# A decoder trunk on eight cores: attention blocks of a head in another order, outputs stored block by block

### What does this kernel compute?

```python
def block(args):                       # one block of 128 queries, all heads
    qi, bi = args
    ...
    sc = jnp.einsum('bthcd,bshcd->bhcts', qi, k).astype(jnp.float32) * scale
    sc = sc + bias[None, :, None]
    sc = jnp.where((dist >= 0)[None, None, None], sc, -jnp.inf)
    p = jax.nn.softmax(sc, axis=-1)
    w = p[:, :, 0] - lam * p[:, :, 1]  # two maps per head
    return jnp.einsum('bhts,bshe->bthe', w.astype(vh.dtype), vh)
...
o = _rmsnorm(o, subln_g, SUBLN_EPS) * (1.0 - lam_init)
y_b = o.reshape(b, s, B_V) * jax.nn.silu(z)
...
m = jax.nn.sigmoid(g_a) * (y_a @ w_branch_a[l]) + jax.nn.sigmoid(g_b) * (y_b @ w_branch_b[l])
```

### Which lines change?

The blocks of a head are taken in the order `ORDER`; every place that took the block number from the step now looks it up. Each block's output goes to a staging buffer of its own (four instead of two) and is stored by itself, 128 partitions of 512 bytes, into a DRAM layout by token block; the merge loads it from there, 4 KB per partition and block, and reads it with a stride. The ratio of the two maps' sums is computed by `tensor_scalar` with two per-partition scalars instead of `scalar_tensor_tensor`.

```diff
@@ -53,11 +53,10 @@
     c_dist = din("c_dist", [128, S])
     y = nc.dram_tensor("y", [S, D], F32, kind="ExternalOutput").ap()
     yaT = nc.dram_tensor("yaT", [D, S], BF16, kind="Internal").ap()
-    ybT = nc.dram_tensor("ybT", [D, S], BF16, kind="Internal").ap()
+    yb_d = nc.dram_tensor("yb_d", [NT, 128, D], BF16, kind="Internal").ap()
     sgT = [nc.dram_tensor("sgT%d" % i, [D, S], BF16, kind="Internal").ap() for i in range(2)]
     mT = nc.dram_tensor("mT", [D, S], BF16, kind="Internal").ap()
     yaTv = yaT.rearrange("(k p) t -> p k t", p=128)
-    ybTv = ybT.rearrange("(k p) t -> p k t", p=128)
     mTv = mT.rearrange("(k p) t -> p k t", p=128)
 
 
@@ -107,7 +106,7 @@
     wT = [at("wT%d" % i, [128, S], BF16, X + 57344 + 4096 * i) for i in range(2)]
     qT = at("qT", [128, 2, S], BF16, X + 65536)
     kT = [at("kT%d" % i, [128, 2, S], BF16, X + 73728 + 8192 * i) for i in range(2)]
-    ybst = [at("ybst%d" % i, [128, 2, 512], BF16, X + 90112 + 2048 * i) for i in range(2)]
+    ybst = [at("ybst%d" % i, [128, 256], BF16, X + 90112 + 512 * i) for i in range(4)]
     tz = [at("tz%d" % i, [128, 256], F32, X + 94208 + 1024 * i) for i in range(2)]
     zt = [at("zt%d" % i, [128, 256], F32, X + 96256 + 1024 * i) for i in range(2)]
     yn = [at("yn%d" % i, [128, 256], BF16, X + 98304 + 512 * i) for i in range(2)]
@@ -148,7 +147,7 @@
     scbB = at("scbB", [128, DC, 128], BF16, X + 94208)
     gate_bc = at("gate_bc", [128, D], F32, C)
     ya_s = [at("ya%d" % i, [128, DC, 512], BF16, X + 16384 * i) for i in range(NB)]
-    yb_s = [at("yb%d" % i, [128, DC, 512], BF16, RH + 16384 * i) for i in range(NB)]
+    yb_s = [at("yb%d" % i, [128, 4, DC, 128], BF16, RH + 16384 * i) for i in range(NB)]
     sg_s = [[at("sg%d_%d" % (f_, i), [128, 1024], BF16, X + 65536 + 2048 * (2 * f_ + i)) for i in range(2)] for f_ in range(2)]
     m0 = at("m0", [128, DC, 512], BF16, X + 73728)
     t1 = [at("t1_%d" % i, [128, 512], F32, X + 90112 + 2048 * i) for i in range(2)]
@@ -194,10 +193,14 @@
         return list(range(16 + 2 * s, 18 + 2 * s)) if s < NR else []
 
 
+    ORDER = [0, 5, 1, 9, 2, 13, 3, 15, 4, 14, 6, 11, 7, 10, 8, 12]
+    turn = {tt: i for i, tt in enumerate(ORDER)}
+
+
     piece = {}
     for R in range(NR):
         for c in range(2):
-            for b in range((R % NT) // 4 + 1):
+            for b in range(ORDER[R % NT] // 4 + 1):
                 piece[(R, c, b)] = len(piece)
     NP_ = len(piece)
     fill = {}
@@ -205,11 +208,11 @@
         if 0 <= s - 3 < NR:
             fill[("y", s - 3)] = len(fill)
         if 0 <= s - 1 < NR:
-            for b in range((s - 1) % NT // 8 + 1):
+            for b in range(ORDER[(s - 1) % NT] // 8 + 1):
                 fill[("w", s - 1, b)] = len(fill)
 
     def last_fill(R):
-        return fill[("w", R, R % NT // 8)]
+        return fill[("w", R, ORDER[R % NT] // 8)]
 
 
     jobs = []
@@ -279,7 +282,7 @@
         s_pl = sem("o_meansq_pool")
         s_rsl = sem("o_rstd")
         s_y = sem("yb_normed")
-        s_ybst = [sem("yb%d_stored" % i) for i in range(2)]
+        s_ybst = [sem("yb%d_stored" % i) for i in range(4)]
         s_wsp = sem("spatial_landed")
         s_wtri = sem("spatial_masked")
         s_wtr = sem("spatial_transposed")
@@ -413,15 +416,14 @@
                         sp.wait_ge(s_xs, tt - 1)
                     load_x(tt)
 
-                for gq in range(NB * H):
-                    h, tb = divmod(gq, NB)
-                    sp.wait_ge(s_tev, fill[("y", 4 * gq + 3)] + 1)
-                    sp.dma_start(out=ybT[h * 256:(h + 1) * 256, tb * 512:(tb + 1) * 512].rearrange("(e p) t -> p e t", p=128),
-                                 in_=ybst[gq % 2][:]).then_inc(s_ybst[gq % 2], 16)
-                    if gq in (NB * H - 3, NB * H - 2):
-                        for n_ in (0, 1) if gq == NB * H - 3 else (2, 3):
-                            sp.wait_ge(s_gfd, 4 * (n_ + 1))
-                            sp.dma_start(out=sgT[0][n_ * 128:(n_ + 1) * 128, :], in_=gst[n_ % 2][:]).then_inc(s_gst[n_ % 2], 16)
+                for R in range(NR):
+                    h, tt = R // NT, ORDER[R % NT]
+                    sp.wait_ge(s_tev, fill[("y", R)] + 1)
+                    sp.dma_start(out=yb_d[tt, :, h * 256:(h + 1) * 256], in_=ybst[R % 4][:]).then_inc(s_ybst[R % 4], 16)
+                    if R in (NR - 9, NR - 7, NR - 5, NR - 3):
+                        n_ = (R - NR + 9) // 2
+                        sp.wait_ge(s_gfd, 4 * (n_ + 1))
+                        sp.dma_start(out=sgT[0][n_ * 128:(n_ + 1) * 128, :], in_=gst[n_ % 2][:]).then_inc(s_gst[n_ % 2], 16)
 
                 sp.wait_ge(s_S, NP_)
                 sp.dma_start(out=wtmp[:], in_=w_sp.rearrange("g t s -> t g s")).then_inc(s_wsp, 16)
@@ -444,8 +446,8 @@
                     sp.wait_ge(s_gev, 4 * (n_ - 7))
                     f_, r_ = divmod(n_, DC)
                     sp.dma_start(out=sgT[f_][r_ * 128:(r_ + 1) * 128, :], in_=gst[n_ % 2][:]).then_inc(s_gst[n_ % 2], 16)
-                for i in range(2):
-                    sp.wait_ge(s_ybst[i], 16 * (NB * H // 2))
+                for i in range(4):
+                    sp.wait_ge(s_ybst[i], 16 * (NR // 4))
                 for tb in range(NB):
                     for jj in range(4):
                         q = 4 * tb + jj
@@ -453,7 +455,8 @@
                         sp.wait_ge(s_gev, 80 + q + 1)
                         sp.dma_start(out=sgT[1][r_ * 128:(r_ + 1) * 128, tb * 512:(tb + 1) * 512],
                                      in_=gstp[q % 8]).then_inc(s_gsp[q % 8], 16)
-                    sp.dma_start(out=yb_s[tb][:], in_=ybTv[:, :, tb * 512:(tb + 1) * 512]).then_inc(s_yl[tb], 16)
+                    sp.dma_start(out=yb_s[tb][:], in_=yb_d[4 * tb:4 * tb + 4].rearrange("r p (k t) -> p r k t", k=DC)
+                                 ).then_inc(s_yl[tb], 16)
                 for i in range(2):
                     sp.wait_ge(s_gst[i], 16 * 14)
 
@@ -523,7 +526,7 @@
                     kind, h, _z, tt = groups[n]
                     pool.wait_ge(s_zop, m + 1)
                     if h:
-                        pool.wait_ge(s_y, NT * (h - 1) + tt + 1)
+                        pool.wait_ge(s_y, NT * (h - 1) + turn[tt] + 1)
                     pool.tensor_tensor(out=gz[:, tt, :], in0=zt[m % 2][:], in1=G2h[:], op=ALU.mult).then_inc(s_gz, 1)
 
                 pool.wait_ge(s_lam, 5)
@@ -672,7 +675,7 @@
                                 nq += 1
 
                 def scores(R, c, b):
-                    h, tt = divmod(R, NT)
+                    h, tt = R // NT, ORDER[R % NT]
                     p = piece[(R, c, b)]
                     n = min(512, (tt + 1) * 128 - 512 * b)
                     if b == 0 and c == 0:
@@ -684,7 +687,7 @@
                               rhs=kT[h % 2][:, c, 512 * b:512 * b + n], start=True, stop=True).then_inc(s_S, 1)
 
                 def turn_w(R):
-                    tt = R % NT
+                    tt = ORDER[R % NT]
                     pe.wait_ge(s_w, R + 1)
                     for b in range(tt // 8 + 1):
                         u = fill[("w", R, b)]
@@ -721,7 +724,7 @@
                     gens = [project(n) for n in ns]
                     for slot in range(8):
                         c, b = divmod(slot, 4)
-                        if s < NR and b <= (s % NT) // 4:
+                        if s < NR and b <= ORDER[s % NT] // 4:
                             scores(s, c, b)
                         if slot == 1 and 0 <= s - 3 < NR:
                             turn_y(s - 3)
@@ -850,7 +853,7 @@
                             pe.wait_ge(s_mt, 2 * (u - 4) + 2)
                         for k in range(DC):
                             ins = pe.matmul(ps[2 * (u % 4) + 1], lhsT=slab[n % 2][:, k, 256 + jj * 128:256 + (jj + 1) * 128],
-                                            rhs=yb_s[tb][:, k, :], start=(k == 0), stop=(k == DC - 1))
+                                            rhs=yb_s[tb][:, :, k, :], start=(k == 0), stop=(k == DC - 1))
                         ins.then_inc(s_mmm, 1)
 
 
@@ -955,15 +958,13 @@
 
                 def copy_y(R):
                     u = fill[("y", R)]
-                    gq = R // 4
-                    if R % 4 == 0 and gq >= 2:
-                        act.wait_ge(s_ybst[gq % 2], 16 * (gq // 2))
+                    if R >= 4:
+                        act.wait_ge(s_ybst[R % 4], 16 * (R // 4))
                     act.wait_ge(s_tb, u + 1)
-                    act.activation(out=ybst[gq % 2][:, :, (R % 4) * 128:(R % 4 + 1) * 128],
-                                   in_=psb[:, 5 + u % 2, 0:256].rearrange("p (e t) -> p e t", e=2), func=AF.Copy).then_inc(s_tev, 1)
+                    act.activation(out=ybst[R % 4][:], in_=psb[:, 5 + u % 2, 0:256], func=AF.Copy).then_inc(s_tev, 1)
 
                 def copy_w(R):
-                    tt = R % NT
+                    tt = ORDER[R % NT]
                     for b in range(tt // 8 + 1):
                         u = fill[("w", R, b)]
```

(14 more changed lines are left out.)

### What does the profiler show before the change?

One profiled execution on the slowest core, in us unless ns is written; L12 is line 12 of the kernel. 1 busy time (PEld: TensorE's weight loads), 2 busy tenths in 40 slices (PEclk: granted clock), 3 DMA queues, 4 the chain that ended last, 5 costly groups with the idle time before them and its releaser, 6 DMA issues.

```text
span 3438.2 us, 46789 instructions; the slowest of 8 cores (3412.5 to 3438.2 us)
## 1 busy us (share of the span) xinstructions
PE 3057.9 (89%) x16150; PEld 1498.1 (44%) x16460; DVE 1426.9 (42%) x2139; ACT 1137.7 (33%) x2071; POOL 493.4 (14%) x765
## 2 busy tenths in 40 slices
PE   0279898989899999989999999998888999999698
PEld 0244454545454544444444444443333444444243
DVE  1227877878787878781003222220000011222143
ACT  2344555555555555552225333331111100000011
POOL 0002121212112121210000000000000022222243
PEclk9989999999999999999999999998999999999899
DMA  9933141322222222224132424247434835353863
GB/s 284 281 89 40 21 59 13 51 31 32 32 32 35 32 32 32 32 50 93 29 45 36 66 45 67 44 78 179 80 74 80 191 80 101 86 98 90 181 222 121
DMA packets 242052, 280.47 MB, mean 82 GB/s; under 512 B 6816, under 2 KB 219168, under 8 KB 233248
## 3 DMA queue, kind: packets, MB, share of 16 engines
q0 software_dynamic: 173520, 109.09, 25.3%
q1 hardware_dynamic: 68304, 168.36, 15.0%
HBM read 329.89 MB, written 56.62 MB: 112 GB/s over the span
## 4 chain that ended last, share of the span: by engine, by line
PE 81%; DMA 8%; issue 5%; DVE 4%; ACT 1%; another core or an unknown queue 0%; SPq 0%; POOL 0%; DVEq 0%; POOLq 0%; ACTq 0%
PE psall L792 13%; PE psall L651 13%; PE psall L655 12%; PE psall L825 10%; PE psall L754 6%; PE psall L844 6%; PE psall L852 6%; PE psall L864 6%; DMA wch<-w_ada 3%; PE psall L683 3%; PE psall L705 2%; DMA ring<-w_in 2%; DVE Sb L1155 2%; PE psall L694 2%; DMA xt<-x 2%
## 5 line engine op out<-in xcount | busy, mean ns | idle before, releaser
L655 PE MATMUL psall<-hT,ring 128*128 128x512 bf16 x2473 | 625.8, 382 | 21.1 <-DVE hT L1114 12.2
L651 PE MATMUL psall<-ring,hT 128*128 128x512 bf16 x1986 | 488.9, 380 | 3.3
L792 PE MATMUL psall<-hT,ring 128*128 128x512 bf16 x2003 | 444.1, 379 | 3.5 <-ACT XY L1018 1.1
L1139 DVE SCALAR_TENSOR_TENSOR Sb<-dist,psall 128x512 f32<-128x512 f32 (+3 forms) x640 | 370.6, 603 | 144.6 <-PE psall L683 138.4
L825 PE MATMUL psall<-hT,ring 128*128 128x512 bf16 x1506 | 342.5, 388 | 68.8 <-DMA ring<-w_in 62.7
L655 PEld LDWEIGHTS psall<-hT,ring 128*128 128x128 bf16 x2560 | 242.7, 98 | 262.6 <-issue 26.8
L1143 DVE TENSOR_REDUCE nm<-Sb 128x1 f32<-128x128 f32 (+15 forms) x256 | 329.3, 1286 | 26.4
L953 ACT ACTIVATE Sb<-Sb,nm 128x128 bf16<-128x128 f32 (+15 forms) x256 | 307.2, 1200 | 46.6 <-DVE nm L1143 46.2
L792 PEld LDWEIGHTS psall<-hT,ring 128*128 128x128 bf16 x2048 | 199.0, 98 | 235.7 <-issue 1.6
L651 PEld LDWEIGHTS psall<-ring,hT 128*128 128x128 bf16 x2048 | 194.3, 98 | 194.5 <-issue 0.5
L825 PEld LDWEIGHTS psall<-hT,ring 128*128 128x128 bf16 x1536 | 152.8, 100 | 258.2 <-issue 85.1
(11 more groups left out here) (114 smaller groups left out, 2917.8 us busy)
## 6 DMA issues: line engine op xcount, KB each, us to landing
ring<-w_in POOLq DMA_DIRECT2D x48, 1024.0 KB, 20.8
wch<-w_ada SPq DMA_DIRECT2D x16, 2048.0 KB, 32.0
ring<-w_in POOLq DMA_DIRECT2D x12, 2048.0 KB, 19.0
xt<-x SPq DMA_DIRECT2D x16, 1024.0 KB, 20.4
sg<-sgT SPq DMA_DIRECT2D x64, 256.0 KB, 3.9
xo<-x SPq DMA_DIRECT2D x16, 1024.0 KB, 6.4
y<-xo SPq DMA_DIRECT2D x16, 1024.0 KB, 5.7
sgT<-gst SPq DMA_DIRECT2D x28, 512.0 KB, 2.7
```

The lines of the kernel that those rows point to most:

```text
L651: ins = pe.matmul(p_, lhsT=hT[:, tb, k, r * 128:(r + 1) * 128], rhs=sl[:, k, :], start=(k == 0), stop=(k == DC - 1))
L655: ins = pe.matmul(p_, lhsT=sl[:, k, off:off + 128], rhs=hT[:, gr[3], k, :], start=(k == 0), stop=(k == DC - 1))
L792: ins = pe.matmul(p_, lhsT=slab[n % 2][:, k, off:off + 128], rhs=hT[:, 2 * hf + q % 2, k, :], start=(k == 0), stop=(k == DC - 1))
L1139: dve.scalar_tensor_tensor(out=Sb[i][c][:, 512 * b:512 * b + n], in0=dist[:, x0:x0 + n], scalar=slopes[h], in1=ps[2 + p % 3][:, 0:n], op0= ...
```

### How fast was the old version?

| | before |
|---|---|
| time, median of 3 runs | 3435.45 us (3432.18 to 3435.99) |
| the profiled execution: its time | 3439.74 us |
| its span, slowest core (core 4) | 3438.2 us |
| spans of the eight cores | 3412.5 to 3438.2 us |
| mean granted TensorE clock | 0.978 (core 4) to 0.983 |
| busy, share of the span: TensorE / VectorE / ScalarE / GpSimd | 89% / 42% / 33% / 14% |
| attention, 300 to 1560 us, mean of 90 us: TensorE / VectorE / ScalarE | 83.5 / 72.2 / 49.2 us |

### What did the forecast say?

TensorE, with holes, was taken to bound the attention stage. Holes of 10 us per head less 6 us of remaining stops gave 4 to 5 us per head, 35 us in all: 3435 less 35 is 3400 us, range 3378 to 3428 us.

### Faster or slower?

The kernel needs nearly the same time, 0.41% more.

The changed kernel took 3450.34 us (median of 6 runs) against 3439.43 us of the kernel before (median of 6). The ratio is 1.0041, 95% interval 1.0022 to 1.0059: slower by about 14 us, between 8 and 20. Every ratio in this document leaves out the runs in which the cores of one die were granted a markedly lower TensorE clock than the others, which the medians still contain.

The account below looks back on a forecast made before the run.

Parts of the forecast that it names:

- VectorE's load, rising through a head, makes holes at its end: Attention stage: long steps cost VectorE over 13 us; paired with short ones, TensorE's holes (84 us, some 10 per head) close.
- long blocks of 1664 columns and more would still stop TensorE: Attention stage: latency before a long block's map transposes stops TensorE 1 to 2 us, four blocks per head, about 6 us.
- this leaves 4 to 5 us per head, 35 us in all: Attention stage: gain once 6 us of remaining stops per head are taken from 10 us of holes.
- the ratio by the two-scalar operation brings 5 us: Map ratio, 472 ns x128: may shrink by 0.2 us, on the path only in four long blocks per head; 5 us.
- stores and layout lie off the path: Output stores and the layout reloaded by the merge: smaller stores and the new layout were expected off the path.
- the strongest danger was the chain of a long block landing in a short step: Attention stage: long blocks each stop TensorE 3 us or more, 12 us per head, near 3450 us; slower given 0.08.

### Why was the prediction wrong?

The forecast was 3400 us (3378 to 3428), faster; the kernel came out at 3450.34 us, slower by 0.41%.

The main cause: with long query blocks in the steps that project V and z, VectorE reaches the z operation, which frees a PSUM bank for a following projection group, only behind the bias and row maximum of a long block. TensorE waited 62 us for it where it had not waited at all, against 56 us less in its other waits (83.9 to 28.0 us). And the clock fell to half 10 to 12 times per core instead of 3 or 4, 77 of 86 times at the end of one of the new waits, which cost another 14.5 us. With those z operations moved ahead of the long work, and nothing else, the kernel took 3405.72 us, 0.89% less than before.

- *That VectorE's load, rising through a head, makes holes at its end, and that alternating long and short blocks closes them.* Right. TensorE's wait for the combined map fell from 34.3 to 4.6 us, and with the z operations moved ahead the time fell below that of before. With the alternation kept to blocks 8 to 15 the attention stage gained only 8.4 us.
- *That long blocks of 1664 columns and more would still stop TensorE for about 6 us per head.* Right in number and size, not in place. With the z operations moved, TensorE stopped four times per head, 6.5 us in all, each time in the step behind one of the blocks 12 to 15; but it stopped before the transposes of the normalised output (51.8 us), which VectorE makes behind the long block's row maximum, and hardly before those of the map (4.5 us). In the changed kernel itself the two waits were 28.0 us, 3.5 us per head, since TensorE stood at the z operations instead.
- *That this leaves 4 to 5 us per head, 35 us in all.* This is the step that failed: nothing was gained, and the stage took 15.7 us more. The sum followed only the two waits that the trace of before showed. TensorE depends on VectorE for a third thing, the bank of the projection group two before, and this wait was zero because V and z were projected while blocks were short; it stays zero in an order that keeps the blocks over 1024 keys out of those steps. The projection steps are tied to the step number, the blocks were moved against them, and the forecast never asked which block would then meet which group. With that dependency out of the way the attention stage takes 35.0 us less than before. That it is the forecast's figure to the microsecond is partly luck: moving the z operations gives 3.9 us in the old order too, which leaves 31.1 us to the new one, and TensorE's idle time fell by 29.1 us, 3.6 per head.
- *That the ratio by the two-scalar operation brings 5 us.* The forecast of 3400 us is 3435 less 35, so this gain is named but not in it. The operation fell from 472 to 273 ns, but with the order put back the attention stage took 1358.0 us against 1358.5: no gain that shows. Part of the 0.2 us is paid again by the next operation (below).
- *That stores and layout lie off the path.* Right as far as shown: with the blocks in ascending order and both kept, the attention stage was unchanged, and the merge with its output took 712.3 us against 712.5. Neither was tried alone.
- *That the strongest danger was the chain of a long block landing in a short step, for 12 us of stops per head and a time near 3450 us.* Both numbers came out (93.5 us of idle time over 8 heads, 3450.34 us), by luck, since the mechanism was another: the changed kernel's wait for the map was 4.6 us, and moving the z operations alone turned the loss into a gain with every long block still next to a short step.
- *The clock* was in no term of the sum. Before the change 89.4 us of idle time went with 5.6 us lost to the clock; after it 93.5 us went with 20.1 us. The total of the waits hardly changed, but core 4 before had eight waits over 2.05 us in the stage, one at the end of each head, and core 5 after had 18.

### What carries over to other kernels?

When work is reordered on one engine, list everything that the other engines take from it in program order, also what costs no wait today: a release that is free only because its neighbours are short becomes a wait when they grow. Here the small operation that frees a PSUM bank belongs ahead of the long ones, and that one move was worth 50.7 us of the stage in the new order and 3.9 in the old. And look at how long the single holes are and where they stand, not at their sum alone: here 4 us more of idle time came with 14.5 us more lost to the clock.

### What did the runs show of the hardware?

**VectorE operations with two SBUF inputs wait for GpSimd, but for their first 0.20 us.** The ratio of the kernel before, a two-input operation on 128x1 elements, took between 218 and 762 ns. Of its 128 executions on core 4, the 64 with no GpSimd operation beside them took 0.22 us each, and the 64 beside GpSimd's `gz` operation took 0.69 to 0.76 us and ended within 0.02 us of it. One of these:

```profile
1108.61 0.75 DVE L1152 SCALAR_TENSOR_TENSOR rr<-rl,neglam,lsum 128x1 f32<-128x1 f32 x1
1108.62 0.72 POOL L527 TENSOR_TENSOR gz<-zt,G2h 128x256 bf16<-128x256 f32 x1 [2.87 <-DVE zt L1164]
1109.47 0.89 DVE L1155 SCALAR_TENSOR_TENSOR Sb<-Sb,rr,Sb 128x640 bf16<-128x640 bf16 x1
```

With the two-scalar form and the blocks in ascending order it took 272 to 275 ns every time, beside `gz` or not, and the combination behind it, of the same 640 columns, became the one that waits, 1.04 instead of 0.89 us:

```profile
1106.64 0.27 DVE L1153 TENSOR_SCALAR rr<-rl,neglam,lsum 128x1 f32<-128x1 f32 x1
1106.66 0.72 POOL L530 TENSOR_TENSOR gz<-zt,G2h 128x256 bf16<-128x256 f32 x1 [2.87 <-DVE zt L1165]
1107.03 1.04 DVE L1156 SCALAR_TENSOR_TENSOR Sb<-Sb,rr,Sb 128x640 bf16<-128x640 bf16 x1
```

The Trainium skill, in "SBUF — State Buffer", section "SBUF: two separate sides", says that a VectorE operation with two SBUF inputs and a GpSimd operation that reads SBUF exclude each other at a shared pair of ports, that whoever starts first holds it for its whole instruction, and that the other fully blocks. These rows agree in kind: the two-input forms stretch, the one-tensor form does not. They add a size. The ratio shown had 0.73 us of `gz` before it and took 0.53 us longer than alone; the combination shown had 0.35 us before it and took 0.15 us longer. The difference is 0.20 us both times, and 0.19 to 0.22 us in all 64 ratios of the kernel before and all 64 combinations beside `gz` with the two-scalar form. It is as if the first 0.20 us of such an operation ran on beside `gz` and only the rest waited. GpSimd's spans are rough in a profile, and the port itself was not tested by a run of its own.

**Half clock from short waits.** In the changed kernel the dip at 1148 us followed a single wait of 2.69 us, with one of 1.20 us some 7 us ahead of it. Equal waits did and did not bring one: of the 18 waits over 2.05 us on core 5 in the attention stage 11 were followed by half clock, and of the eight on core 4 before, of 2.08 to 3.31 us, three were. So the changed kernel had more dips because it had more such waits, and what decides in the single case was not isolated.
